# Second key group squared by ScalarE, and the recurrence's gate rows broadcast by transfers through DRAM

### What does this kernel compute?

```python
# latent attention, 16 heads in 4 groups of 4
k = jnp.concatenate([kv[..., :MLA_NOPE], k_rope], axis=-1)
k = rms_norm_2(k, k_gain)            # mean of k*k over 96
...
# recurrence, 4 heads, one sequence of 512, causal
gates = GATE_CAP * jnp.tanh((h @ w_if + b_if) / GATE_CAP)
bcum = jnp.cumsum(lf, axis=-1)
dmat = bcum[..., :, None] - bcum[..., None, :] + li[..., None, :]
dmat = jnp.where(causal, dmat, -jnp.inf)
m_t = jnp.maximum(inter, jnp.max(dmat, axis=-1))
w_intra = jnp.exp(dmat - m_t[..., None])
qk = jnp.einsum('bhtd,bhsd->bhts', qc, kc) * w_intra
```

### What does the change do?

ScalarE squares the keys of head group 1, after it has emptied heads 0 and 1 and before the exponentials of head 0; GpSimd keeps groups 2 and 3. In the recurrence the selector, its load and the copy `AROW` are gone. GpSimd's queue writes `RA` to DRAM and then loads each of its four rows into all 128 partitions, 256 KB for each head, into memory that is free by then (the latent attention's keys and chunk mask, and the scratch that held the selector). VectorE waits for all four transfers before it adds the mask of head 0, and reads the rows from SBUF instead of PSUM. TensorE's selector product of each head goes, with the wait before it.

```diff
@@ latent attention, ScalarE
                 for what in heads01:
                     empty(what)
+                squares(1, 1)
                 exps(0)
@@ latent attention, GpSimd
-                for g in range(1, 4):
+                for g in range(2, 4):
                     pool.wait_ge(xn.sem, xn.at(g + 1))
@@ recurrence
+            ROWS_OUT = nc.dram_tensor("gate_rows_dram", [LH, S], F32, kind="Internal").ap()
+            ROWS = (KEYROWS[:, 0:S], KEYROWS[:, S:2 * S], CM[:, 0, :], SCR[:, 15360:15360 + S])
@@ recurrence, SyncE
-                sp.dma_start(SEL[:, :, :], A["c_sel"]).then_inc(stage_ld.sem, 16)
@@ recurrence, GpSimd
+            @block.gpsimd
+            def _(pool):
+                pool.wait_ge(v1.sem, v1.at(6))
+                pool.dma_start(ROWS_OUT, RA).then_inc(row_st.sem, 16)
+                pool.wait_ge(row_st.sem, row_st.at(16))
+                for h in range(LH):
+                    pool.dma_start(ROWS[h], ROWS_OUT[h:h + 1, :].to_broadcast([P, S])).then_inc(row_ld.sem, 16)
@@ recurrence, TensorE, scores(h)
-                    if h:
-                        pe.wait_ge(smx.sem, smx.at(4 * h))
-                    pe.wait_ge(v1.sem, v1.at(10))
-                    pe.matmul(PS[:, 5, :], SEL[:, h, :], AROW[:, :], start=True, stop=True).then_inc(bcd.sem, 1)
@@ recurrence, VectorE
-                dve.tensor_copy(AROW[:, :], RA).then_inc(v1.sem, 1)
...
-                    dve.wait_ge(bcd.sem, bcd.at(h + 1))
+                    dve.wait_ge(row_ld.sem, row_ld.at(16 * LH))
...
-                        dve.tensor_tensor(ZB[:, off[t]:off[t] + w], PS[:, 5, 0:w], CM[:, 1, S - w:S], ADD).then_inc(smx.sem, 1)
+                        dve.tensor_tensor(ZB[:, off[t]:off[t] + w], ROWS[h][:, 0:w], CM[:, 1, S - w:S], ADD).then_inc(smx.sem, 1)
```

More of the change, by code:

```diff
@@ L212, in build @@
         WFL = sb("gate_weights_lo", [P, KD, 36], F32R)
-        SEL = SCR[0:LH, 15360:15872].rearrange("p (h n) -> p h n", h=LH)
-        AROW = SCR[0:LH, 15872:16384]
         EM = SM[:, 400:416].rearrange("p (t h) -> p t h", t=NT)
@@ L293, in build @@
         n_sv = count("norm_squares_beside")
+        row_st = count("rows_written_out")
+        row_ld = count("rows_in_all_partitions")
         x_ld = count("last_tiles_landed")
@@ L2398, in _ @@
                 job(("f", 0, 5))
-                pe.wait_ge(v1.sem, v1.at(11))
+                pe.wait_ge(v1.sem, v1.at(10))
                 for h in range(LH - 1):
@@ L2455, in _ @@
                 norm.hi(act, 1)
-                act.wait_ge(stage_ld.sem, stage_ld.at(64))
+                act.wait_ge(stage_ld.sem, stage_ld.at(48))
                 for c in range(2):
@@ L2630, in mlstm @@
                 s.passed(4 * LH)
-            for s in (ond, pvd, rcp, bcd, ms, rt, rs, fr):
+            for s in (ond, pvd, rcp, ms, rt, rs, fr):
                 s.passed(LH)
-            stage_ld.passed(64); a1.passed(6); v1.passed(11); c_cast.passed(1); tp.passed(2 * LH); ev.passed(emptied[-1])
+            stage_ld.passed(48); row_st.passed(16); row_ld.passed(16 * LH); a1.passed(6); v1.passed(10); c_cast.passed(1); tp.passed(2 * LH); ev.passed(emptied[-1])
             gate.passed(2); drained.passed(2 * LH); th.passed(2 * LH)
@@ L2710, in constants @@
     c["c_rope2"] = np.stack([np.cos(a), np.sin(a)], 0).astype(np.float32).reshape(2, NT, P, 16).transpose(2, 0, 1, 3)
[L2711 to L2714, removed]
     return {k: np.ascontiguousarray(v) for k, v in c.items()}
```

### What does the profiler show before the change?

How to read it: one execution, slowest core, us unless ns; L and a number is a source line. 1 busy time by engine, 2 the same in 40 slices (tenths; PEclk the granted TensorE clock), 3 DMA queues, 4 the chain that set the end, 5 groups by cost and what they waited for, 6 DMA issues and landing times.

```text
span 2024.2 us, 24613 instructions
## 1 busy us (share of the span) xinstructions
PE 2006.0 (99%) x9978; PEld 1695.8 (84%) x9978; DVE 943.2 (47%) x1326; ACT 837.4 (41%) x1174; POOL 30.5 (2%) x41
## 2 busy tenths in 40 slices
PE   8999999999999999999999999999999999999999
PEld 6888888888888888888889888888888789888887
DVE  5654453345434434676745443334543455343443
ACT  5333324235433333567745333333455544333232
POOL 1000000000000000020000000000000000000000
PEclk9999999999999999999999999999999999999999
DMA  7232222333232333211012333223222122323322
GB/s 236 76 91 74 79 64 78 104 102 107 84 104 89 98 104 100 70 57 44 22 42 88 103 101 104 94 92 104 64 84 84 63 72 96 104 83 103 103 91 79
DMA packets 161872, 178.84 MB, mean 88 GB/s; under 512 B 7017, under 2 KB 124350, under 8 KB 161666
## 3 DMA queue, kind: packets, MB, share of 16 engines
q1 hardware_dynamic: 160754, 176.62, 27.4%
q0 software_dynamic: 1024, 1.12, 0.2%
q10 hardware_dynamic: 16, 0.00, 0.0%
HBM read 174.51 MB, written 2.10 MB: 87 GB/s over the span
## 4 chain that ended last, share of the span: by engine, by line
PE 94%; DVE 3%; ACT 1%; DMA 0%; issue 0%; SPq 0%; ACTq 0%; DVEq 0%
PE psum L82 28%; PE psum L84 28%; PE psum L83 28%; PE psum L1947 2%; PE psum L1925 2%; PE psum L871 1%; PE psum L2371 1%; PE psum L849 1%; PE psum L1935 1%; PE psum L479 1%; DVE weights_lo L327 1%; PE psum L1903 1%; PE psum L2354 0%; PE psum L857 0%; ACT weights_hi L321 0%; DMA raw_weights<-in_w_in_dram 0%
## 5 line engine op out<-in xcount | busy, mean ns | idle before, releaser
L82 PE MATMUL psum<-norm_T_hi,weights_hi 128*128 128x512 f32 (+1 forms) x1440 | 538.6, 374 | 0.7 <-DVE norm_T_lo L521 0.5
L84 PE MATMUL psum<-norm_T_hi,weights_lo 128*128 128x512 f32 (+1 forms) x1440 | 533.6, 371 | 0.0
L83 PE MATMUL psum<-norm_T_lo,weights_hi 128*128 128x512 f32 (+1 forms) x1440 | 533.2, 370 | 0.0
L82 PE MATMUL psum<-weights_hi,act_T_hi 128*128 128x512 f32 (+1 forms) x912 | 353.7, 388 | 0.0
L84 PE MATMUL psum<-weights_hi,act_T_lo 128*128 128x512 f32 (+1 forms) x912 | 352.4, 386 | 0.0
L83 PE MATMUL psum<-weights_lo,act_T_hi 128*128 128x512 f32 (+1 forms) x912 | 352.3, 386 | 0.0
L1461 ACT ACTIVATE weights_hi<-raw_weights 128x2048 fp32r<-128x2048 f32 x92 | 175.7, 1910 | 343.8 <-PE psum L84 343.8
L84 PEld LDWEIGHTS psum<-norm_T_hi,weights_lo 128*128 128x128 f32 x1440 | 271.2, 188 | 46.9
L82 PEld LDWEIGHTS psum<-norm_T_hi,weights_hi 128*128 128x128 f32 x1440 | 271.4, 188 | 46.5 <-DVE norm_T_lo L521 0.8
L83 PEld LDWEIGHTS psum<-norm_T_lo,weights_hi 128*128 128x128 f32 x1440 | 271.4, 189 | 45.3
L1555 DVE TENSOR_TENSOR weights_lo<-raw_weights,weights_hi 128x2048 fp32r<-128x2048 f32 x92 | 210.9, 2292 | 110.4 <-ACT weights_hi L1461 110.4
(11 more groups left out here) (275 smaller groups left out, 1802.7 us busy)
## 6 DMA issues: line engine op xcount, KB each, us to landing
raw_weights<-in_ffn_w_dram SPq DMA_DIRECT2D x64, 1024.0 KB, 5.2
raw_weights<-in_w_up_dram SPq DMA_DIRECT2D x16, 1024.0 KB, 5.4
raw_weights<-in_w_down_dram SPq DMA_DIRECT2D x16, 1024.0 KB, 5.0
raw_weights<-in_w_in_dram SPq DMA_DIRECT2D x26, 512.0 KB, 5.1
raw_weights<-in_w_in_dram SPq DMA_DIRECT2D x11, 1024.0 KB, 5.1
raw_weights<-in_mlstm_w_in_dram SPq DMA_DIRECT2D x8, 1024.0 KB, 5.1
raw_weights<-in_w_in_dram SPq DMA_DIRECT2D x24, 256.0 KB, 3.4
raw_weights<-in_w_out_dram SPq DMA_DIRECT2D x4, 1024.0 KB, 5.0
```

Of the source, the lines that this page charges most:

```text
L82: pe.matmul(out, ah, bh, start=start, stop=False)
L83: pe.matmul(out, ah, bl, start=False, stop=False)
L84: return pe.matmul(out, al, bh, start=False, stop=stop)
```

### How long did it take before?

| what | value |
| --- | --- |
| time, median of three | 2027.56 us |
| the profiled execution, its own time | 2025.99 us |
| its span | 2024.2 us |
| TensorE busy | 2006.0 us (99%) |
| VectorE, ScalarE, GpSimd busy | 943.2, 837.4, 30.5 us |
| share of TensorE in the chain that ended last | 94% |
| granted TensorE clock, mean | 0.999 of full speed |
| five ScalarE squarings of 128x1536 (line 2011), min/median/max | 1477/1484/1489 ns |
| three GpSimd squarings of 128x1536 (line 2088), same | 2747/2747/3049 ns |
| eight selector products (line 2350), same | 587/640/692 ns |
| GpSimd's own transfers of small pieces, issue to landing, same | 1.5/1.9/5.1 us |
| first transposes of the recurrence's head 0 (line 2360) start at | 1498.36 us |

### Faster or slower?

The edit hardly moved the run time (-0.46%).

The changed kernel took 2017.5 us (median of five runs, 2017.04 to 2017.61). The kernel before, in the five runs beside it, took 2027.47 us (2024.02 to 2027.77); the ratio is 0.9954 with a 95% interval of 0.9939 to 0.9969. The kernel before spreads by over 3 us and the changed one by 0.6 us. The two profiled spans differ by as much, 2024.2 and 2015.8 us.

What follows compares the result with a forecast made beforehand. The prediction took TensorE to bound both stages; 4.2 us from the recurrence and 1.8 us from the latent attention sum to 6.0 us, from 2027.6 to 2021.5 us, with a range of 2018.5 to 2025 us.

Steps and rivals of the forecast that it cites:

- the latent attention's term, 1.8 us: Latent attention: ScalarE squaring lets head 0's exponentials end about 1.3 us earlier, transposes 1.3 to 2.2 us; 1.8 us taken.
- TensorE bounds both stages: Both stages: the change gains only what it takes out of TensorE's own sequence or its waits.
- The recurrence, forecast at 4.2 us: Recurrence: each head's selector product goes, 1.05 us from its start to the scores' start; four heads give 4.2 us.
- The rows' transfers land in 8 to 12 us and stay hidden: Recurrence: store and four loads take 8 to 12 us beside the weights; no TensorE wait expected there.
- GpSimd's square holds up VectorE, and the mask behind it is late: Latent attention: GpSimd's squaring holds VectorE up for 2.4 us; TensorE waits 2.25 us for the late mask.
- The way to a slower kernel: Recurrence: loads land some 15 us after VectorE would begin the mask, transposes wait about 10 us; 2032 us; slower 0.05.
- the path through ScalarE: Latent attention: head 0's exponentials end about 1.3 us earlier despite ScalarE's 1.5 us square; the transposes behind them follow.
- The starting point, 2027.6 us: Whole kernel: the time before the change, from which the forecast subtracted 6.0 us.

### Why was the prediction right in its direction and 4 us short in its size?

The main cause of the measured gain is time taken out of TensorE's own sequence, in two places. The four selector products of the recurrence were worth 4.6 us: put back into the changed kernel, with nothing reading them, they brought the time from 2017.5 to 2022.14 us. The early wait of the latent attention, with the half clock behind it, was worth 3.8 us: with only the square of the second key group moved to ScalarE the kernel took 2022.10 us against 2025.88. The sum is 8.4 us, the whole distance from 2025.88 to 2017.5. The forecast was 2021.5 us, with a range that began at 2018.5 us. The step that failed is the latent attention's term, 1.8 us, which left TensorE's clock out.

**TensorE bounds both stages: right, with its clock as a third term.** The forecast counted TensorE's work and its waits, "and nothing else"; each change acted through its work, its wait or its clock. VectorE's idle time of 5.74 us ahead of the recurrence's first mask, until the rows had landed, cost nothing.

**The recurrence, forecast at 4.2 us: right in mechanism, a little small.** The sum took the distance from the selector product's start to the scores' start, 1.05 us, four times. The distance between the neighbours on both sides fell from 3.44 to 2.20 us, which is 1.24 us a head: the product also had 0.1 us of idle time ahead of it, and the scores behind it ran 0.1 us longer (2.43 against 2.32 us). Four heads make 5.0 us in the traces, and the times give 4.5 to 4.8. In the two profiles the parts add up to the spans' 8.4 us: 3.8 and 5.0 gained, and 0.4 us by which the changed kernel's run was behind at 20 us already (20.67 against 20.30 for the same product), where nothing was changed. Why it started later was not pursued.

**The rows' transfers land in 8 to 12 us and stay hidden: right that they are hidden, slightly low in size.** From the row being ready to the first mask it took 12.9 us (1469.70 to 1482.61), and the first head's transposes began at 1493.70 without a wait, 4.66 us earlier than before. The way to a slower kernel, transposes that wait for late rows, did not come.

**GpSimd's square holds up VectorE, and the mask behind it is late: right.** VectorE's 128x256 operation ahead of the latent attention's first mask took 2.85 us beside the square. It took 0.43 us with the square gone, and 0.42 us when GpSimd did the same square 4.6 us later. The kernel with the later square took 2022.10 us, as much as with ScalarE squaring: what counted was the moment, not the engine. The Trainium skill, "SBUF — State Buffer", section "SBUF: two separate sides", says that the port pair which VectorE and GpSimd share is an exclusive lock for a whole instruction, taken also by a VectorE operation with two SBUF inputs against a GpSimd operation that reads SBUF. The traces agree: the 128x256 operation ended 0.3 us after the square (909.61 and 909.33), and a mask that reads PSUM and one SBUF operand kept its 0.69 us beside a square.

**The latent attention, forecast at 1.8 us: this step failed, by half.** The sum counted the wait of TensorE and left out what the wait does to TensorE's clock. In the profile of before, a 2.25 us wait was followed by 3.4 us at a granted clock of half (1.2 GHz of 2.4), 1.7 us lost; in another run with the same wait 3.1 us were lost. With nine unused products in the wait, VectorE just as late and head 1's scores starting just as late, the clock stayed at 1.00 and the kernel took 2024.29 us against 2025.88, so the clock was worth about 1.6 us. The wait itself was worth the other 2.2 us (2024.29 against 2022.10), at the top of the 1.3 to 2.2 us that were allowed for it. The numbers of before hinted at the clock: its mean was given as 0.999, and a loss of 0.1% of 2024 us would be 2 us. The Trainium skill, "TensorE: Matmul & The Clock Gate", section "Part 1: The HAM clock gate", has the array at 1.2 GHz when idle and at 2.4 GHz when busy, which agrees with the two levels seen here.

The low end of that range, 1.3 us, came from the path through ScalarE: exponentials that end earlier, with transposes behind them. It was not what bound. Head 0's transposes need an exponential of head 0, and TensorE does head 1's scores ahead of them. Before, the first exponential ended at 912.86 and the scores at 915.76, and the transposes began at 915.56; with GpSimd's square started later, the three times were 910.44, 911.80 and 911.64. The transposes went by the scores (their modelled ends overlap a little), so the wait ahead of these scores counted in full.

**The starting point, 2027.6 us: 1.7 us too high.** It was the median of three runs of a kernel whose times fall near 2024.2, 2025.9 or 2027.4 us, with a mean granted clock of 1.000, 0.999 or 0.998 (6, 14 and 7 of 27 runs). Over these 27 runs its median is 2025.88 us. The miss of 4.0 us is thus 1.7 us of starting point, 2.0 us of latent attention (3.8 against 1.8) and 0.4 us of products (4.6 against 4.2), with rounding; the first part is the luck of three runs.

### What carries over to other kernels?

Where TensorE is 99% busy, a product that only broadcasts a row costs its full time at each use, and a row whose broadcast is not needed for some 13 us can travel through DRAM at no cost. A wait of TensorE is priced with the granted clock of the microseconds behind it: here a 2.2 us wait cost 2.2, 3.8 or 5.3 us from run to run (2024.25, 2025.87 and 2027.38 against 2022.10 us). A VectorE operation with two SBUF inputs should not run beside a GpSimd operation that reads SBUF where VectorE is about to release TensorE; a later start of the GpSimd operation served as well as another engine.

### What did the runs show of the hardware that was not expected?

- A single idle gap of 2.25 us in a TensorE stream that was otherwise full was followed by 3.4 us at half the granted clock in one profiled run, and by half clock over 6.3 us of work in another. The clock fell 0.8 us after TensorE had resumed (at 912.8) in the one, and 0.5 us before it resumed (at 911.5) in the other. In 6 of 27 runs the mean granted clock was 1.000. With the gap filled but for 0.18 us it was 1.000 in ten of ten.
- This gap makes the kernel before spread over three groups of times, 1.5 to 1.6 us apart, which the mean granted clock of each run tells apart (1.000, 0.999, 0.998). Without it the spread fell from over 3 us to 0.6 us in the changed kernel, and to 0.4 us with GpSimd's square started later. A spread in such steps is a reason to look at the clock of each run. Not every slower run is of this kind: two runs, 1.0 and 2.1 us above the median of their kernels, had a clock of 1.000.
- The selector product contracts only 4 partitions, and yet cost 1.24 us, as much as five of the 128-partition products around it, which follow one another at 0.23 us. In the kernel those take operands of type float32r, and the selector product plain float32. The scores behind it, plain float32 too but over 128 partitions, take 2.32 us for 1280 columns, 1.8 ns a column; the selector product's 1.24 us for 512 columns are 2.4 ns. So the few partitions saved nothing, and the type is the likely reason for the price, though no run here changed it.
